# Gate and up weights of both feed-forward phases in blocks of 512 columns in place of 256

## What was changed

Two blocks of 256 columns are kept as one of 512; the eleventh stays alone, with 256. The 11 gate and 11 up casts of each phase become 6 and 6, and the rows of 256 columns that a cast reads and writes become rows of 512. TensorE waits once for each block of 512 columns in place of each of 256. Blocks are named by pairs in the loads of the second phase: two of them (columns 0 to 1023) are loaded during the sample scan, the other four (columns 1024 to 2815) after the mixer. Matmuls, their order and their sizes are the same.

```diff
-    W2S = dscr("w2s", [11, 128, 4096], BF16)
+    W2S = dscr("w2s", [6, 128, 8192], BF16)
...
+    F["GP"] = [(a.get([128, 8, 512 if j < 5 else 256], BF16), a.get([128, 8, 512 if j < 5 else 256], BF16)) for j in range(6)]
     for j in range(11):
-        F["WG"].append(a.get([128, 8, 256], BF16))
-        F["WU"].append(a.get([128, 8, 256], BF16))
+        for name, pair in zip(("WG", "WU"), F["GP"][j // 2]):
+            F[name].append(pair[:, :, (j % 2) * 256:(j % 2) * 256 + 256])
...
                     if t == 0 and o == 0:
-                        pe.wait_ge(*wgu[j].at(j))
+                        pe.wait_ge(*wgu[j // 2].at(j // 2))
...
             else:
-                g.dma_start(out=F["WG"][j], in_=cols(wg[0], 0, 8, j * 256, 256)).then_inc(*WGUd[j].up())
-                g.dma_start(out=F["WU"][j], in_=cols(wu[0], 0, 8, j * 256, 256)).then_inc(*WGUd[j].up((j,)))
+                n = 512 if j < 5 else 256
+                g.dma_start(out=F["GP"][j][0], in_=cols(wg[0], 0, 8, j * 512, n)).then_inc(*WGUd[j].up())
+                g.dma_start(out=F["GP"][j][1], in_=cols(wu[0], 0, 8, j * 512, n)).then_inc(*WGUd[j].up((j,)))
...
             if i < 11:
-                d = W2S[j]
-                g.dma_start(out=d[:, 0:2048].rearrange("p (k c) -> p k c", k=8), in_=cols(wg[1], 0, 8, j * 256, 256)).then_inc(*FCd[j].up())
-                g.dma_start(out=d[:, 2048:4096].rearrange("p (k c) -> p k c", k=8), in_=cols(wu[1], 0, 8, j * 256, 256)).then_inc(*FCd[j].up((j,)))
+                if j >= 6:
+                    return
+                d, n = W2S[j], 512 if j < 5 else 256
+                g.dma_start(out=d[:, 0:8 * n].rearrange("p (k c) -> p k c", k=8), in_=cols(wg[1], 0, 8, j * 512, n)).then_inc(*FCd[j].up())
+                g.dma_start(out=d[:, 8 * n:16 * n].rearrange("p (k c) -> p k c", k=8), in_=cols(wu[1], 0, 8, j * 512, n)).then_inc(*FCd[j].up((j,)))
...
             if not ph:
-                for j in range(4, 10):
+                for j in range(2, 5):
                     cast_ffn1(j, False)
...
-                cast_ffn1(10, False)
+                cast_ffn1(5, False)
...
-        for j in range(4):
+        for j in range(2):
             cast_ffn1(j, False)
...
         def gu_load(j):
             q.wait_ge(*FCd[j].at(j))
-            q.dma_start(out=F["WG"][j], in_=W2S[j][:, 0:2048].rearrange("p (k c) -> p k c", k=8)).then_inc(*WGU2d[j].up())
-            q.dma_start(out=F["WU"][j], in_=W2S[j][:, 2048:4096].rearrange("p (k c) -> p k c", k=8)).then_inc(*WGU2d[j].up((j,)))
+            n = 512 if j < 5 else 256
+            q.dma_start(out=F["GP"][j][0], in_=W2S[j][:, 0:8 * n].rearrange("p (k c) -> p k c", k=8)).then_inc(*WGU2d[j].up())
+            q.dma_start(out=F["GP"][j][1], in_=W2S[j][:, 8 * n:16 * n].rearrange("p (k c) -> p k c", k=8)).then_inc(*WGU2d[j].up((j,)))
...
-            if b % 2 and b < 10:
-                gu_load(b // 2)
+            if b in (3, 7):
+                gu_load(b // 4)
...
-        for j in range(5, 7):
-            gu_load(j)
-        for j in range(7, 11):
+        for j in range(2, 6):
             gu_load(j)
```

More of the change, by code:

```diff
@@ L328, in build @@
     PLd = Progress(nc, "pool_done", table)
-    WGUd = [Progress(nc, "gate_up_full%d" % j, table, 16) for j in range(11)]
+    WGUd = [Progress(nc, "gate_up_full%d" % j, table, 16) for j in range(6)]
     WDd = [Progress(nc, "down_full%d" % j, table, 16) for j in range(11)]
-    WGU2d = [Progress(nc, "gate_up2_full%d" % j, table, 16) for j in range(11)]
+    WGU2d = [Progress(nc, "gate_up2_full%d" % j, table, 16) for j in range(6)]
     WD2d = [Progress(nc, "down2_full%d" % j, table, 16) for j in range(11)]
```

## The computation

```python
def swiglu(x, wg, wu, wd):
    return (jax.nn.silu(x @ wg) * (x @ wu)) @ wd

def layer(x, pos, rg_h0, rg_buf, ssd_h0, ssd_buf, p):
    x = x + 0.5 * rmsnorm(swiglu(rmsnorm(x, p['n_ffn1_pre']), p['ffn1_wg'], p['ffn1_wu'], p['ffn1_wd']),
                          p['n_ffn1_post'])
    mix, new = mixer(rmsnorm(x, p['n_mix_pre']), pos, rg_h0, rg_buf, ssd_h0, ssd_buf, p)
    x = x + rmsnorm(mix, p['n_mix_post'])
    x = x + 0.5 * rmsnorm(swiglu(rmsnorm(x, p['n_ffn2_pre']), p['ffn2_wg'], p['ffn2_wu'], p['ffn2_wd']),
                          p['n_ffn2_post'])
    return x, new
```

## The kernel as it stood

| what | before |
|---|---|
| time, median of 3 runs | 2904.72 us (2887.12 to 2939.66) |
| time of the profiled execution | 2907.92 us |
| its span on the slowest core (core 6) | 2906.8 us |
| spans of the 8 cores | 2873.8 to 2906.8 us |
| granted TensorE clock, mean of core 6 | 0.906 |
| busy: TensorE matmul, VectorE, ScalarE, GpSimd | 80%, 50%, 46%, 31% |
| DMA packets, mean rate | 287373, 123 GB/s |
| queue q0, the casting DMAs that GpSimd issues | 156656 packets, 64.56 MB, 20.9% of 16 engines |
| TensorE waits for `wd` in the first 330 us | 21.9 us in 9 waits |
| TensorE waits for `wu` in the first 330 us | 4.9 us in 2 waits |

### Profiler output for the unedited kernel

How to read it: one execution, slowest core, us unless ns; L and a number is a source line. 1 busy time by engine, 2 the same in 40 slices (tenths; PEclk the granted TensorE clock), 3 DMA queues, 4 the chain that set the end, 5 groups by cost and what they waited for, 6 DMA issues and landing times.

```text
span 2906.8 us, 48807 instructions; the slowest of 8 cores (2873.8 to 2906.8 us)
## 1 busy us (share of the span) xinstructions
PE 2311.5 (80%) x14378; PEld 1227.3 (42%) x14378; DVE 1440.4 (50%) x2334; ACT 1330.6 (46%) x2626; POOL 908.2 (31%) x1333
## 2 busy tenths in 40 slices
PE   5789896955777898878887888758656539999998
PEld 3234343423444444445444444434245424444444
DVE  1122322125889777878777767853345432322312
ACT  2122322124788766767667666756423222222211
POOL 4211211023776555645555454522100010000100
PEclk9889998987998899999998999979867759999999
DMA  9965635377986444744433522446367574211201
GB/s 174 171 99 87 112 63 101 48 141 117 137 144 152 108 87 130 170 133 137 124 86 120 167 94 82 151 150 219 119 197 222 167 231 156 66 39 50 76 23 51
DMA packets 287373, 356.18 MB, mean 123 GB/s; under 512 B 125686, under 2 KB 221950, under 8 KB 280540
## 3 DMA queue, kind: packets, MB, share of 16 engines
q1 hardware_dynamic: 130460, 288.49, 29.9%
q0 software_dynamic: 156656, 64.56, 20.9%
HBM read 366.25 MB, written 98.04 MB: 160 GB/s over the span
## 4 chain that ended last, share of the span: by engine, by line
PE 51%; DVE 14%; DMA 12%; issue 10%; ACT 7%; POOL 4%; SPq 2%; DVEq 1%; another core or an unknown queue 0%; ACTq 0%; POOLq 0%
PE bank L458 9%; PE bank L461 9%; PE bank L486 8%; PE bank L506 7%; DVE arena L1443 4%; PE bank L678 4%; PE bank L650 2%; DMA arena<-wd 2%; PE bank L522 2%; PE bank L660 2%; PE bank L668 1%; DMA xms<-arena 1%; DVE arena L1509 1%; DMA arena<-mscr 1%; DMA arena<-xp 1%
## 5 line engine op out<-in xcount | busy, mean ns | idle before, releaser
L1443 DVE SCALAR_TENSOR_TENSOR arena<-arena 128x512 f32<-128x512 f32 (+1 forms) x600 | 501.0, 835 | 125.5 <-ACT arena L1026 57.4
L506 PE MATMUL bank<-arena 128*128 128x512 bf16 (+1 forms) x1920 | 414.2, 364 | 134.3 <-DVE arena L1549 43.1
L1414 DVE TENSOR_TENSOR arena<-arena,bank 128x512 bf16<-128x512 f32 x176 | 120.9, 688 | 533.0 <-PE bank L461 499.4
L458 PE MATMUL bank<-arena 128*128 128x512 bf16 x1408 | 344.4, 389 | 38.0 <-DVE arena L1414 10.1
L486 PE MATMUL bank<-arena 128*128 128x512 bf16 (+1 forms) x1496 | 335.3, 383 | 21.9 <-DMA arena<-wd 21.9
L461 PE MATMUL bank<-arena 128*128 128x512 bf16 x1408 | 335.9, 382 | 0.0
L961 ACT ACTIVATE arena<-bank 128x512 f32<-128x512 f32 x176 | 104.6, 597 | 486.2 <-PE bank L458 486.2
L506 PEld LDWEIGHTS bank<-arena 128*128 128x128 bf16 x1920 | 164.9, 102 | 323.6 <-issue 191.8
L486 PEld LDWEIGHTS bank<-arena 128*128 128x128 bf16 (+1 forms) x1496 | 145.9, 99 | 196.4 <-issue 31.2
L458 PEld LDWEIGHTS bank<-arena 128*128 128x128 bf16 x1408 | 135.9, 99 | 202.4 <-issue 55.6
L1780 POOL TENSOR_SCALAR rs<-ss 128x1 f32<-128x1 f32 (+2 forms) x134 | 34.4, 257 | 579.6 <-ACT arena L903 443.2
(11 more groups left out here) (247 smaller groups left out, 4029.5 us busy)
## 6 DMA issues: line engine op xcount, KB each, us to landing
arena<-uscr SPq DMA_DIRECT2D x160, 512.0 KB, 6.1
arena<-mscr SPq DMA_DIRECT2D x40, 1280.0 KB, 8.3
arena<-x SPq DMA_DIRECT2D x46, 512.0 KB, 4.2
x<-arena SPq DMA_DIRECT2D x32, 512.0 KB, 6.4
o_sss<-arena SPq DMA_DIRECT2D x16, 1024.0 KB, 6.0
arena<-xp SPq DMA_DIRECT2D x30, 512.0 KB, 5.5
uscr<-win POOLq DMA_DIRECT2D x48, 256.0 KB, 7.1
arena<-w2s SPq DMA_DIRECT2D x22, 512.0 KB, 11.3
```

What stands on the lines that cost most here:

```text
L458: ins = pe.matmul(pg[:, :], F["WG"][j][:, k, o:o + 128], F["XNT"][:, k, :], start=k == 0, stop=k == 7)
L506: ins = pe.matmul(p[:, 0:t.T], slot[:, k * 256 + off:k * 256 + off + 128], X[:, k, 0:t.T], start=k == 0, stop=k == 7)
L1414: v.tensor_tensor(out=F["HT"][:, fc, :], in0=F["SG"][fc % 2], in1=BANK[2 * (fc % 2) + 1][:, :], op=ALU.mult).then_inc(*DVEd.up(("ht", ph, ...
L1443: v.scalar_tensor_tensor(out=xc[:, 0:T_], in0=wk[:, kk * sh:kk * sh + T_], scalar=PF[:, base + kk:base + kk + 1], in1=xc[:, 0:T_], op0=ALU ...
```

## Forecast, written ahead of the run

The prediction took the casting DMAs to bound the kernel in the first phase's first token tile. Saving 0.5 us on each of 20 casts, 10 us, taken as 8 us, gave 2905 - 8 = 2897 us, range 2880 to 2914 us.

## Timing with the edit

The kernel needs nearly the same time, 0.44% more.

The changed kernel took 2912.62 us (median of 24 runs, 2900.22 us the lowest); the kernel before, run beside it, 2897.47 us. The ratio is 1.0044, with a 95% interval of 1.0025 to 1.0064: some 13 us slower (7 to 19 us), which is within 2%. Some runs of either kernel were slower (up to 3113 us), with a lower granted clock on some cores; the ratios here leave those runs out.

A forecast was written before the change was run, and what follows sets the result against it.

The forecast's parts named there:

- Down blocks 8 us sooner: First phase, first token tile: cheaper gate and up casts let the last down block come 8 us sooner.
- other traffic: First phase: part of the 4.2 us per cast is other traffic, so 8 us is taken of the 10 us.
- Waiting for pairs of blocks: First phase: TensorE waits for pairs, the second landing some us late, but reaches awaited down blocks later; costs nothing.
- The later tiles follow it: After the first token tile: the 8 us all lie on the path, and later tiles come sooner with the down blocks.
- I count nothing: Mixer: ten casts fewer issued, 0.9 us of GpSimd each, off the path; second phase: one block more loaded; neither counted.
- its case for a slower kernel: Bytes, not packets, set the cast rate, the saving falls away, larger bursts delay the mixer's loads some us: 2915 us.
- The second feed-forward phase: Second phase: one block more is loaded after the mixer, ahead of its use; counted as nothing.

## Review

### Why the prediction was wrong

The prediction was 2897 us, 8 us below the median of 2904.72 us that was known then, with a range of 2880 to 2914 us. The measured median of 2912.62 us lies inside that range, near its upper edge, but the kernel got slower by 13 us (7 to 19 us), not faster. That the kernel before has a median of 2897.47 us over all 24 runs, the very number forecast for the changed one, is chance.

**Down blocks 8 us sooner: right in size, not in its terms.** Gate and up casts were taken to be bound by the DMA engines and to get cheaper with half the packets, so that the down blocks behind them in the queue land 8 us sooner. The last one landed 7.0 us sooner in the mean of four traces with a first phase in 512 columns against four with 256, and TensorE's waits for `wd` on the slowest core fell from 21.9 to 14.7 us. The terms were 0.5 us less on each of 20 casts of 0.5 MB, 10 us, less 2 for other traffic. Measured, the gate and up weights of the first 1536 columns landed no sooner (74.9 and 74.7 us), and behind them each 0.5 MB took 3.4 to 3.6 us in place of 4.3 to 4.4 us, some 0.85 us less. That is about what the down casts took with rows of 1024 columns (3.2 to 3.5 us), so, as far as casts at different times can be compared, the saving did not go by the number of packets. That too little was counted for the late casts and too much for the early ones cancels by luck; why the early ones gained nothing is open. Waiting for pairs of blocks cost nothing, as said: one wait of 5.12 us for `wu`, before 4.27 us.

**"The later tiles follow it": only in part.** In the traces the mixer starts 7.8 us sooner in the mean, though the two kinds overlap there, and among kernels run side by side it is 4 to 6 us. With the first phase alone in 512 columns the kernel took 0.9987 of the time before (0.9972 to 1.0003), 4 us less, and in the two kernels that kept the whole change but issued the mixer's casts one for each unit, or two units later, the ratio was 1.0003 and 1.0000 (intervals of about 0.15% to either side). By the mean span of the 8 cores these three kernels are 3.8, 1.9 and 2.5 us ahead of the one before, so some 2 to 4 us of the 8 reach the end, and the time of the slowest core hints at them in the first of the three alone. What takes back the rest isn't settled: the stages behind the first phase differ between traces by as much, and no run separates them.

**"I count nothing" for the mixer: this step failed.** The prediction counted the casts there by GpSimd's issue time, ten issues of 0.9 us off the path, and put the larger bursts only into its case for a slower kernel (2915 us, within 3 us of what came, though that case also wanted the first phase's saving to fall away, which it didn't, and said of the mixer's loads only that they come some us later). It didn't look at what else is in flight when a unit casts 2 MB in place of 1 MB. This is the main cause of the loss. In unit 6 of the mixer the SyncE queue issues four loads of the next tile's activations and then, in order, the small load of diagonal matrices that TensorE needs. Before, the casts of unit 5 had landed 2.5 us ahead of them (mean of 8 cores), and the four issues took 12.48 us on the slowest core. With twice the bytes the casts of units 5 and 6 share the DMA engines with these loads; on the slowest core and three others the four issues take 35 to 37 us and the small load goes out late, on the other four it goes out in time and lands late. It lands 42.8 us after the first activation load was issued in place of 20.9 us (means of 8 cores), and TensorE stands still for 12.7 us (7.8 to 15.4 us on the 8 cores). The runs bear each link out:
- with the mixer's casts alone in 512 columns the kernel took 1.0043 of the time before (1.0025 to 1.0061), with a wait of 16.5 us on the slowest core: the whole loss, without the first phase;
- with rows of 256 columns but two blocks for each unit it took 1.0039 (1.0021 to 1.0057), with a wait of 14.2 us on the slowest core: the bytes of a unit, not the length of the rows;
- with rows of 512 columns but one of a pair's two casts in each unit it took 1.0003 (0.9988 to 1.0018), with no such wait;
- with pairs cast two units later, clear of the activations, it took 1.0000 (0.9984 to 1.0016), with no such wait: the place, not the burst by itself.

Which of the two pairs, that of unit 5 or that of unit 6, weighs more was not separated by a run. On four cores of the changed kernel the pair of unit 5 had landed 5 to 8 us after the first activation load was issued, and the small load still came 38 to 42 us after it, beside the pair of unit 6; a long overlap with the first pair is not needed.

The sum then is -4 us from the first phase and +12 us from the wait, +8 us, against +13 us measured (7 to 19 us). The whole change lost as much as the mixer's casts alone (1.0044 and 1.0043), so in that comparison nothing of the first phase's gain is seen.

The Trainium skill's rule in DMA: Bandwidth & Descriptors, section Bandwidth, is "Batch DMAs to ≥1 MiB for ≥75% of peak". Where casts alone bound the stage, in the first phase, larger ones did come through sooner here (7.0 us). In the mixer casts of 1 MB cost nothing with one in each unit (1.0003), and casts of 0.5 MB cost as much as those of 1 MB when they made 2 MB for a unit (1.0039): there the bytes in flight beside the small load counted, not the size of one DMA.

**The second feed-forward phase: right.** One block more is loaded behind the mixer, which was counted as nothing. The stretch from VectorE's 511th instruction to its last, which holds that phase, has to be compared between kernels alike in the mixer. In the three that load the block later and have no wait in the mixer it took 1958.7 to 1961.0 us, in the two traces of the kernel before 1959.7 and 1959.3 us. With the wait it was 1956.4 us in the changed kernel, and 1956.3 and 1954.6 us in the two that load the block as before.

### What to carry to other kernels

A bulk DMA that nobody waits for soon is free only as long as nothing urgent is in flight beside it: before making it larger, lay its time in flight (issue to landing) over the loads of the other queues, and look above all at the small load that stands behind others in an in-order queue. When a block is doubled, keep the bytes for each step the same, by issuing its halves in turn, or move it clear of the loads; both took away all of the wait here, though neither kernel was measurably faster than the one before (1.0003 and 1.0000). And a gain at the start of a kernel and a loss in its middle of like size have to be read stage by stage, over all cores and more than one trace, since one execution may rank the two kernels the wrong way round, as the two profiled ones did here (2900.64 us for the slower kernel, 2907.92 us for the faster).

### What the runs showed that was not expected

Casts beside it changed the landing of a small load far more than its own size would tell, but only in one place. In unit 6 the load of 128 KB with the diagonal matrices landed 3.2 to 6.5 us after its issue where the casts of a unit made 1 MB or none ran (means of 8 cores in five traces), and 15.9 to 18.3 us after it in the three kernels where they made 2 MB. In the next three units of the changed kernel, which cast 2 MB each as well but load no activations, such a load landed 2.6 to 8.8 us after its issue, and in the kernel before 3.0 to 7.2 us. It took the casts, the activations and the small load together.

And the delay shows in two forms on cores of one execution: in the trace after, four issues of the SyncE queue took 15 to 20 us on four cores and 35 to 37 us on the other four, while the load behind them landed 38 to 46 us after the first issue on all of them. The long issue came where the up cast of the unit before was still in flight when the four loads were issued and stayed so for some 24 us or more, the short one where it had landed within 8 us. So a queue that takes long to issue and a load that takes long to land can be two faces of one crowding of the DMA engines; that they are is a reading of these traces, and no run tested it alone.
